# Token tile 0 before token tile 1 at the stage boundaries of a two-block transformer kernel

### What does this kernel compute?

```python
def rms_norm(x, g):
    xf = x.astype(F32)
    y = xf * lax.rsqrt(jnp.mean(xf * xf, axis=-1, keepdims=True) + EPS)
    return (y * g.astype(F32)).astype(x.dtype)

def swiglu_ffn(h, w_in, w_out):
    g, u = jnp.split(h @ w_in, 2, axis=-1)
    return (jax.nn.silu(g) * u) @ w_out

# first block, for each layer i of 2; m = 0: pool mixer, m = 1: sparse attention (nsa)
        x = x + 0.5 * swiglu_ffn(rms_norm(x, ffn1_norm[i]), ffn1_w_in[i], ffn1_w_out[i])
        h = rms_norm(x, mix_norm[i])
...
        x = x + y
        x = x + memory_cross_attention(rms_norm(x, xattn_norm[i]), rms_norm(mem, mem_norm[i]),
                                       xattn_w_q[i], xattn_w_kv[i], xattn_w_o[i])
        x = x + 0.5 * swiglu_ffn(rms_norm(x, ffn2_norm[i]), ffn2_w_in[i], ffn2_w_out[i])
    return rms_norm(x, final_norm)

# second block
        u = rmsnorm(x, norm_mix[l]) * (1.0 + scale1) + shift1
        aq, ak, av, bq, bkv, biq, bik, biw, cq, ck, cv, g = split_cols(u @ w_in[l])
...
        x = x + gate1 * (merged @ w_o[l])
        u2 = rmsnorm(x, norm_mlp[l]) * (1.0 + scale2) + shift2
        h = jnp.square(jax.nn.relu(u2 @ w_ff1[l]))
        x = x + gate2 * (h @ w_ff2[l])
    return rmsnorm(x, norm_final)
```

### Which lines change?

Each stage that ends in an update of `x` signals `half_done` after the last matmul of tile 0; VectorE adds tile 0 then, and keeps the add of tile 1 (`rest`) for the middle of the next norm. ScalarE squares each tile on its own `x_half` count. TensorE transposes tile 0 (`turn_first`), and tile 1 later (`turn_later`): in a feed-forward or the MLP after the first quarter of `up`, which takes tile 0 through both weight slabs first; in the wide input projection after four steps of its first chunk; before the query and the nsa inputs, whose matmuls take both tiles as one operand, at once. The pool mixer, too, reads both tiles in its first matmuls. The last round of a feed-forward and of the MLP is taken out of the loop: transposes and `down` matmuls of the last two rounds alternate, tile by tile. Some matmuls of zeros go, and some sums of the modulation move in among the matmuls of a projection. The pool mixer, the projections and the head are split by tile on VectorE and ScalarE in the same manner.

```diff
@@ -1381,19 +1397,38 @@
...
+            halves, tails = Count(), Count()
+
             class Dve:
+                rest = None
+
+                def update_rest(self):
+
+                    if self.rest:
+                        self.rest()
...
                 def norm(self, m, mem=False, turn=True, keep=False, modulate=False):
-                    enter()
+                    if self.rest:
+                        stages.next()
+                    else:
+                        enter()
                     self.norms = m
                     dve.wait_ge(gain_in[m % 2], 16 * (m // 2 + 1))
...
                     for t in range(T):
+                        if t:
+                            self.update_rest()
+                            if turn and m:
+                                self.lower_rows(norm_banks(m), (0, 1))
                         dve.wait_ge(rstd_made, 2 * m + t + 1)
                         last = dve.scalar_tensor_tensor(out=to[:, t, :], in0=src[:, t, :], scalar=rstd[:, t:t + 1],
                                                         in1=gain[:, m % 2, :], op0=ALU.mult, op1=ALU.mult)
@@ -1405,8 +1440,9 @@
                         last.then_inc(rows_normed, 1)
                     if m == 0:
                         split(0)
-                    if turn:
@@ -1485,35 +1521,56 @@
...
-                        if b == 1:
-                            made.then_inc(x_half, 1)
-                        if last and c:
-                            step(made) if b == 3 else dve.wait_ge(x_half, 8)
-                            dve.tensor_tensor(xn[:, t, :], x[:, t, :], gain[:, 0, :], ALU.mult).then_inc(x_weighed, 1)
-                    leave()
+
+                    def add(t):
+                        for c in range(2):
+                            at = x[:, t, 512 * c:512 * c + 512]
+                            made = dve.scalar_tensor_tensor(out=at, in0=ps[:, 2 * t + c, :], scalar=0.5, in1=at,
+                                                            op0=ALU.mult, op1=ALU.add)
+                        made.then_inc(x_half, 1)
+
+                    def add_second(n=done.n[3]):
+                        dve.wait_ge(consumed[3], n)
+                        add(1)
+
+                    split(0)
+                    dve.wait_ge(half_done, halves.next())
+                    add(0)
+                    if last:
+                        self.weigh_rows(0)
+                    split(1)
+                    self.rest = add_second
+                    if mem:
+                        self.update_rest()
+                    leave()
@@ -2019,20 +2107,22 @@
                 pe.matmul(o, ll, rh, start=False, stop=False, skip_group_check=True)
                 return pe.matmul(o, lh, rh, start=False, stop=stop, skip_group_check=True)
 
-            def chunk(pair, n, outs, ready=None, between=None):
-
+            def chunk(pair, n, outs, ready=None, between=None, rows_from=None, half=None):
 
                 before = chunk_no.next() - 2
                 if before >= 0:
                     pe.wait_ge(act_evac, before)
                     pe.wait_ge(dve_evac, before)
-                for s in range(2):
-                    pe.wait_ge(lo_ready[pair + s], uses.next(pair + s))
+                slabs = [uses.next(pair + s) for s in range(2)]
                 for j, (kind, *a, o) in enumerate(outs):
-                    if between and j in between:
-                        between[j]()
                     for k in range(KD):
                         s, r = k // 4, k % 4
+                        if between and (j, k) in between:
+                            between[j, k]()
+                        if j == 0 and r == 0:
+                            pe.wait_ge(lo_ready[pair + s], slabs[s])
+                        if rows_from is not None and r == 0:
+                            pe.wait_ge(aT_made, rows_from + 2 * j + s + 1)
                         if ready and ready(j, k):
                             pe.wait_ge(o_kept, ready(j, k))
                         if kind == "N":
@@ -2047,6 +2137,8 @@
                                          k == 0, k == KD - 1)
                         if j == len(outs) - 1 and r == 3:
                             last.then_inc(consumed[pair + s], 1)
+                        if half and j == 0 and k == KD - 1:
+                            last.then_inc(half, 1)
 
             def rows(b):
                 return [("N", t, 0, 512, ps[:, b + t, :]) for t in range(T)]
@@ -2080,27 +2172,40 @@
                 pe.matmul(ps[:, bank, :], ones, ada_parts[n // 6][:, c, :], start=True, stop=True).then_inc(ada_summed, 1)
 
             class Pe:
+                later = None
+
+                def turn_later(self):
+
+                    if self.later:
+                        self.later()
+                    self.later = None
+
+                def turn_first(self, normed, banks):
+
+                    turn_rows(normed, banks, (0, 1))
+                    c_turned.next(4)
+                    self.later = lambda: turn_rows(normed, banks, (2, 3))
+
                 def head(self):
-                    keep_clock(26, 6)
-                    enter()
-                    turn_rows(20)
-                    c_turned.next(4)
+                    keep_clock(12, 7)
+                    stages.next()
+                    self.turn_first(20, range(4))
 
                 def norm(self, m, mem=False, turn=True, keep=False, modulate=False):
-                    if m in (4, 7, 8):
-                        keep_clock(20)
-                    enter()
-                    if m == 3:
-                        keep_clock(10)
-                    if m == 9:
-                        keep_clock(8, 2)
+                    if m == 0:
+                        enter()
+                        turn_rows(0)
+                        c_turned.next(4)
+                        return
+                    stages.next()
+                    if turn:
+                        self.turn_first(2 * m, norm_banks(m))
                     if m == 12:
                         pe.wait_ge(mod_kept, 10)
                         sum_parts(10, 6)
                         sum_parts(11, 7)
-                    if turn:
-                        turn_rows(2 * m)
-                        c_turned.next(4)
+                    if m in (3, 7, 8):
+                        keep_clock(10, 2 if m == 3 else 7)
@@ -2122,43 +2227,49 @@
...
-                        for s in range(2):
+                        first = type(i) is int and i == 0
+                        for s, t in ((0, 0), (1, 0), (0, 1), (1, 1)) if first else ((0, 0), (0, 1), (1, 0), (1, 1)):
                             pe.wait_ge(lo_ready[s], ub[s] + i + 1)
                             h, lw = (w[:, s, :].rearrange("p (k n) -> p k n", k=4) for w in (whi, wlo))
-                            for t in range(T):
-                                if type(i) is int and i == 0:
-                                    pe.wait_ge(aT_made, rows_ready + 2 * t + s + 1)
-                                tok = slice(t * P, (t + 1) * P)
-                                for r in range(4):
-                                    k = 4 * s + r
-                                    last = parts(ps[:, 4 + t, :], aT_hi[:, k, tok], aT_lo[:, k, tok], h[:, r, :],
-                                                 lw[:, r, :], k == 0, k == KD - 1)
-                                if s == 1 and t == 0:
-                                    last.then_inc(gate_half, 1)
-                            last.then_inc(consumed[s], 1)
+                            if first:
+                                pe.wait_ge(aT_made, rows_ready + 2 * t + s + 1)
+                            tok = slice(t * P, (t + 1) * P)
+                            for r in range(4):
+                                k = 4 * s + r
+                                last = parts(ps[:, 4 + t, :], aT_hi[:, k, tok], aT_lo[:, k, tok], h[:, r, :],
+                                             lw[:, r, :], k == 0, k == KD - 1)
+                            if t:
+                                last.then_inc(consumed[s], 1)
+                            elif s:
+                                last.then_inc(gate_half, 1)
+                            elif first:
+                                self.turn_later()
+
...
+                    def down(i):
+                        pe.wait_ge(lo_ready[2], ub[2] + i + 1)
                         pe.wait_ge(hT_made, fb + i + 1)
-                        if mem and stop:
-                            turn_rows(None, (4, 5, 7, 6), (3,))
-                            c_turned.next(4)
-                        h, lw = (w[:, slot, :].rearrange("p (k c n) -> p k c n", k=2, c=2) for w in (whi, wlo))
@@ -2169,20 +2280,38 @@
                     for b in range(4):
...
-                    with pe.Fori(1, rounds) as i:
+                    with pe.Fori(1, rounds - 1) as i:
                         up(i)
-                        down(i - 1, False)
```

(129 more changed lines are left out.)

257 lines of the change are left out of this document (152 added, 105 removed).

### Where does the old version spend its time?

How to read it: one execution, slowest core, us unless ns; L and a number is a source line. 1 busy time by engine, 2 the same in 40 slices (tenths; PEclk the granted TensorE clock), 3 DMA queues, 4 the chain that set the end, 5 groups by cost and what they waited for, 6 DMA issues and landing times.

```text
span 1754.1 us, 22230 instructions
## 1 busy us (share of the span) xinstructions
PE 1645.8 (94%) x8575; PEld 1374.8 (78%) x8575; DVE 1038.7 (59%) x1320; ACT 787.3 (45%) x964; POOL 101.0 (6%) x145
## 2 busy tenths in 40 slices
PE   6999987999999999999988899999989999799996
PEld 6888876888888888878975687888777977668884
DVE  4577645567665576745568446555556775665543
ACT  4444432545444344433358445555444455344431
POOL 1000001010000000001000003000010030100000
PEclk9999998999999999999999999999989999999998
DMA  8687734177774478753350234655655531455540
GB/s 289 203 290 240 243 136 168 49 249 264 259 251 174 156 264 266 241 186 106 110 191 1 98 107 161 206 181 188 193 192 185 167 121 63 155 196 188 180 165 24
DMA packets 210195, 311.74 MB, mean 178 GB/s; under 512 B 16537, under 2 KB 145589, under 8 KB 209872
## 3 DMA queue, kind: packets, MB, share of 16 engines
q1 hardware_dynamic: 204112, 288.90, 49.4%
q0 software_dynamic: 6016, 21.94, 3.7%
HBM read 306.59 MB, written 4.21 MB: 177 GB/s over the span
## 4 chain that ended last, share of the span: by engine, by line
PE 87%; DVE 5%; ACT 3%; issue 1%; POOL 1%; PEld 1%; DMA 0%; DVEq 0%; PEldq 0%; ACTq 0%; SPq 0%; POOLq 0%
PE ps L2018 26%; PE ps L2020 26%; PE ps L2019 26%; PE ps L2144 1%; DVE wlo L1329 1%; PE ps L2254 1%; PE ps L2231 1%; PE ps L2378 1%; PE ps L2063 1%; PE ps L2073 1%; ACT xn L1051 1%; ACT xn L825 1%; DMA raw<-in_xattn_w_kv 0%; DVE xn L1398 0%; PE ps L2657 0%
## 5 line engine op out<-in xcount | busy, mean ns | idle before, releaser
L1329 DVE TENSOR_TENSOR wlo<-raw,whi 128x2048 fp32r<-128x2048 f32 x255 | 583.3, 2306 | 244.5 <-ACT whi L767 243.7
L767 ACT ACTIVATE whi<-raw 128x2048 fp32r<-128x2048 f32 x255 | 481.6, 1910 | 199.1 <-PE ps L2020 175.5
L2018 PE MATMUL ps<-wlo,aT_hi 128*128 128x512 f32 (+1 forms) x1280 | 498.5, 389 | 15.0 <-DVE aT_lo L1362 9.3
L2020 PE MATMUL ps<-whi,aT_hi 128*128 128x512 f32 (+1 forms) x1280 | 491.3, 384 | 0.0
L2019 PE MATMUL ps<-whi,aT_lo 128*128 128x512 f32 (+1 forms) x1280 | 491.2, 384 | 0.0
L2018 PEld LDWEIGHTS ps<-wlo,aT_hi 128*128 128x128 f32 x1280 | 242.3, 189 | 64.2 <-issue 12.1
L2020 PEld LDWEIGHTS ps<-whi,aT_hi 128*128 128x128 f32 x1280 | 242.2, 189 | 47.5
L2019 PEld LDWEIGHTS ps<-whi,aT_lo 128*128 128x128 f32 x1280 | 242.6, 190 | 45.0 <-issue 0.2
L2018 PE MATMUL ps<-wlo,hT_hi 128*128 128x512 f32 x480 | 188.0, 392 | 5.4 <-DVE hT_lo L1453 3.0
L2020 PE MATMUL ps<-whi,hT_hi 128*128 128x512 f32 x480 | 187.6, 391 | 0.0
L2019 PE MATMUL ps<-whi,hT_lo 128*128 128x512 f32 x480 | 187.3, 390 | 0.0
(11 more groups left out here) (307 smaller groups left out, 1286.1 us busy)
## 6 DMA issues: line engine op xcount, KB each, us to landing
raw<-in_ffn_w_in SPq DMA_DIRECT2D x176, 512.0 KB, 4.9
raw<-in_ffn_w_out SPq DMA_DIRECT2D x88, 512.0 KB, 4.3
raw<-in_w_ff SPq DMA_DIRECT2D x64, 512.0 KB, 4.8
raw<-in_ada_w SPq DMA_DIRECT2D x48, 512.0 KB, 5.6
raw<-in_w_in SPq DMA_DIRECT2D x48, 512.0 KB, 4.5
raw<-in_xattn_w_kv SPq DMA_DIRECT2D x32, 512.0 KB, 6.9
raw<-in_xattn_w_q SPq DMA_DIRECT2D x16, 512.0 KB, 5.0
raw<-in_xattn_w_o SPq DMA_DIRECT2D x16, 512.0 KB, 5.5
```

Of the source, the lines that this page charges most:

```text
L767: act.activation(to, of, ACT.Copy).then_inc(hi_ready[slot], 1)
L1329: dve.tensor_tensor(lo, of, hi, ALU.subtract).then_inc(lo_ready[slot], 1)
L2018: pe.matmul(o, lh, rl, start=start, stop=False, skip_group_check=True)
L2020: return pe.matmul(o, lh, rh, start=False, stop=stop, skip_group_check=True)
```

### What were the times without the change?

| what | value |
|---|---|
| time, median of 3 runs | 1758.0 us (1755.47 to 1760.63) |
| the profiled execution's own time | 1755.86 us |
| its span | 1754.1 us |
| TensorE busy (matmuls) | 1645.8 us, 94% |
| VectorE busy | 1038.7 us, 59% |
| ScalarE busy | 787.3 us, 45% |
| GpSimd busy | 101.0 us, 6% |
| chain that ended last, TensorE's share | 87% |
| chain that ended last, VectorE's and ScalarE's shares | 5% and 3% |
| mean granted TensorE clock | 0.980 of full speed |
| HBM traffic over the span | 177 GB/s |

### What happened to the run time?

The kernel needs nearly the same time, 0.49% less.

| | time, median | runs |
|---|---|---|
| kernel before | 1755.76 us | 5 (1754.17 to 1760.63) |
| changed kernel | 1748.78 us | 5 (1746.91 to 1756.13) |

The ratio is 0.9951 (95% interval 0.9927 to 0.9974): faster by half a per cent, clear of the noise and far less than forecast. The mean granted clock of the profiled executions hardly moved, from 0.980 to 0.978. The profiled execution took 1747.18 us, with a span of 1745.4 us.

A forecast was written before the change was run, and what follows sets the result against it. TensorE bounds the kernel except at stage boundaries, where it waits for VectorE, ScalarE and GpSimd. Savings of 4.5, 5, 6, 8, 10, 7 and 2.5 us sum to 43, giving 1715 us; predicted 1716, range 1701 to 1735.

The forecast's parts named there:

- Tile 0's chain can hide under tile 1's matmuls: At projection and feed-forward ends, tile 0's chain (about 5 us) can run under tile 1's 24 matmuls (about 5.4 us).
- 8 us at the MLP and 5 at the last feed-forward: Savings at two boundaries whose next stage starts with tile 0 alone, leaving only transposes and splits in the wait.
- 2.5 us at each of four boundaries where both tiles are wanted: At pool, two queries and nsa, tile 1's chain stays after the last matmul; 2.5 us saved each, 10 in sum.
- About 7 us from the last rounds and 2.5 at the end: Hidden-row splits leave the chain: 1.5 us in three feed-forwards, 2.4 in the MLP; tile 0's two final operations save 2.5.
- VectorE's order takes some back: VectorE works in order, so slab splits or tile 1's add ahead of tile 0's rows take back some gain; no size.
- The granted clock: Shorter waits may raise it, some microseconds more saved; or it falls through ten stretches, costing 64 us: 1779 (slower: chance 0.03).

### Why was the prediction right in its direction and wrong in its size?

The measured 1748.78 us lie above the range of 1701 to 1735 us. The main cause of the small gain: the change won 25.8 us at the ends of stages, where 43 were forecast, and lost 22.2 us at the starts of the stages right behind them, for which the forecast's sum held nothing. At a start TensorE now begins with tile 0 alone and meets what is no sooner ready than before: split weight slabs, hidden rows, and tile 1's rows, whose transposes (1.1 us) now stand inside the next stage. About 3.3 of the 22.2 us go with a lower granted clock at two of these starts.

The lead itself is not what costs. With tile 0's add held back until tile 1's matmuls were done, so that there was no lead, the starts still lost 24.8 us against the kernel before, while the ends lost 14.2 us in place of winning 25.8. So what came with the lead (tile 0 through both slabs first, sums in TensorE's stream, fewer matmuls of zeros) costs about 34 us in all, and the lead pays for it first. How much each of these costs was not separated.

With three edits that let weight slabs be split sooner the changed kernel went from a ratio of 0.9951 to 0.9912 (1742.28 us), and the three stretches they touched became 10.2 us shorter (8.3 without the part that the clock gave). Of the 8.3 us, 6.0 are at the starts: about a third of their loss without the clock's part. For the rest of it the traces show the waits, but no run took them away.

**"Tile 0's chain can hide under tile 1's matmuls."** Right, and shown: with tile 0's add held back until tile 1's matmuls were done, the kernel took 1792.2 us, 43 us more than with the lead, 39.9 of them at the ends of stages. That this is also the forecast's sum is luck: the forecast was against the kernel before. At the plainest boundary, from a projection to its feed-forward, 5.1 us were gained where 4.5 were forecast, and at the head 6.4 where 6 were.

**"8 us at the MLP and 5 at the last feed-forward."** Wrong: 0.4 and -0.2. The boundaries themselves did shrink, from 12.67 to 7.69 us and from 7.62 to 2.33, between the last matmul of the projection and the first of the next stage. But there the modulation's sums had filled the wait for nothing, and the change put them among the projection's matmuls, a cost that the forecast left out: ahead of the last feed-forward 1.77 us of wait for GpSimd and 3.1 us of sums, and a projection of 27.2 us in place of 21.8. With ten of the twelve sums narrowed to 8 of 512 columns, which leaves most of their work out, the MLP's end was 3.4 us shorter, and 1.3 of that came back in its first round. The other was only 1.2 us shorter: the wait for GpSimd's adds stayed, and the matmuls behind it ran at a granted clock of 0.50.

**"2.5 us at each of four boundaries where both tiles are wanted."** Too high: 2.0 at the first query; 2.2 at the second, of which 1.0 came ahead of the boundary, in a projection with a granted clock of 1.00 in place of 0.95; and next to nothing at the pool mixer and nsa once the 1.5 us of the last round are taken off their 1.6 and 1.3. There tile 1's add stands behind tile 0's scaling in VectorE's queue; with it moved ahead, the pool mixer came 2.7 us sooner. At the first query the same edit gave nothing: ten matmuls of zeros ran from 282.08 to 286.6 us while the rows were ready at 284.98.

**"About 7 us from the last rounds and 2.5 at the end."** Right: 7.1 us over the MLP and the end, 2.7 of them behind the last matmul, with 1.5 us each in two feed-forwards. The forecast counted a third one, but in the two others work that stood there already (the transposes of the memory rows, the sums) had filled the wait.

**"VectorE's order takes some back."** This is the step that failed. It was named and given no price; between the same matmuls of the two traces the starts cost 22.2 us. The sum of 43 us counted each boundary up to the next stage's first matmul, and not up to where the next stage runs at its old pace. At the head TensorE started the wide projection 9.1 us sooner, while VectorE finished the head 0.4 us sooner: TensorE then met unsplit slabs and lost 5.9 us within two chunks. Without the lead it lost 6.1 there: with or without it TensorE starts 11.05 us ahead of VectorE's end of the head, in the old kernel 2.33 us. In five first rounds the new tile order frees slab 0 a quarter of a round later, VectorE splits it ahead of the hidden product, and TensorE waits 1.0 to 1.4 us; with the old order restored in the two feed-forwards that had no lead to win, the round went from 13.7 to 12.3 us.

**The granted clock.** Forecast as a chance either way, with 64 us more as the worst case; the mean was 0.980 before and 0.978 after, and explains neither the gain nor the shortfall.

In sum: 43 us forecast, less 17 at ends of stages that gave less than priced, less 22 at starts that were not priced, and about 5 us more elsewhere (chiefly 2.2 in the first key and value projection, which now waits for its slabs one at a time, and 3.3 in attention stretches, which no edit touches): 9 us between the two profiles, 7 between the medians. With slabs split sooner, tile 1 put first, and most of the sums' work left out, all at once, the kernel took 1735.22 us, ratio 0.9869. The rest of the distance to the forecast of 1716 us is still mostly in the three first rounds behind a norm, 14.9 to 17.2 us there against 12.3 to 13.0 before, and in the wide chunks, 30.8 against 27.0.

### What carries over to other kernels?

Price a shorter boundary up to the point where the next stage runs at its old pace: a stage that starts with half of its rows takes its weights and the other half's work in another order, and gains only as far as the engines that prepare them are ready sooner too. Run the change also without the part that is meant to win: that prices the rest of it. Work that sat in a wait for nothing (sums, matmuls of zeros) has a price once the wait is gone, and a filler with a fixed place can become the wait. Compare two traces by the time between the same matmuls, stretch by stretch, so that a gain and its loss are not hidden in one total.

### What the hardware did that was not expected

The same instructions took different times in stretches that no edit touches. The windows of nsa attention, without the projection behind it, of the second cross attention, and of the second block's attention, in the changed kernel and in the one with tile 1's add moved ahead of tile 0's scaling (window, its length; busy time and count of TensorE's matmuls, its weight loads, VectorE, ScalarE, GpSimd; granted clock, DMA share, GB/s):

```profile
889.90:975.40 85.50, 72.77 (x576) 51.94 (x576) 59.58 (x246) 59.14 (x187) 0.00 (x0) 0.94 0.18 61
1005.20:1045.70 40.50, 38.97 (x273) 36.72 (x273) 19.15 (x33) 17.07 (x33) 0.00 (x0) 1.00 0.32 105
1389.80:1477.20 87.40, 81.40 (x494) 63.50 (x493) 59.60 (x166) 47.02 (x123) 13.81 (x10) 1.00 0.26 88
```

```profile
884.60:976.30 91.70, 79.25 (x576) 56.42 (x576) 59.52 (x246) 59.14 (x187) 0.00 (x0) 0.86 0.17 57
1006.10:1048.10 42.00, 40.45 (x272) 38.22 (x273) 19.14 (x33) 17.09 (x33) 0.00 (x0) 0.96 0.31 101
1392.90:1483.00 90.10, 84.11 (x495) 65.47 (x493) 60.57 (x166) 47.15 (x124) 13.72 (x10) 0.96 0.25 88
```

The counts agree, VectorE's and ScalarE's times agree, and the granted clock differs: 0.94, 1.00 and 1.00 against 0.86, 0.96 and 0.96, for 213.4 us against 223.8. Ten microseconds is more than most of the effects sought here. These stretches start at another moment in each variant; whether that decides their clock was not tested.

Matmuls right after a wait could run at the lower of TensorE's two levels: with tile 1's add moved ahead, eight transposes at the first query took 1.97 us after 3.84 us of idle, at a granted clock of 0.50, and 1.03 us later in the same boundary, at 1.00. Not each wait did it: at the head, after 3.25 us of idle, the changed kernel's eight transposes took 1.96 us and those of the kernel with slabs split sooner 1.09. The Trainium skill, "TensorE: Matmul & The Clock Gate", section "What's actually happening", says that an idle TensorE is given 1.2 GHz and a busy one 2.4. The near doubling from 1.03 to 1.97 us agrees with these two levels.

VectorE's two slab splits beside GpSimd's adds of 1x1024 (1056.26 to 1067.44 us, three in 11.18 us) took 7.00 us, against 4.49 us for two in the wide projection:

```profile
1057.01 1.28 DVE L1663 TENSOR_TENSOR x<-x,ps 128x512 f32<-128x512 f32 x2 [2.98 <-PE ps L2108]
1058.21 7.00 DVE L1345 TENSOR_TENSOR wlo<-raw,whi 128x2048 fp32r<-128x2048 f32 x2
```

The Trainium skill, "SBUF — State Buffer", section "SBUF: two separate sides", has VectorE and GpSimd share a port pair as an exclusive lock, which a VectorE operation with two SBUF inputs needs against a GpSimd operation that reads SBUF. The split reads two SBUF tensors, and its stretched time agrees with it; the adds were not timed alone.
